# One accumulator per tile over all heads in the second layer's experts, with the next block's root mean square norm made in the same stage

**Profile.** One profiled execution on the slowest core, in us unless ns is written; L12 is line 12 of the kernel. 1 busy time (PEld: TensorE's weight loads), 2 busy tenths in 40 slices (PEclk: granted clock), 3 DMA queues, 4 the chain that ended last, 5 costly groups with the idle time before them and its releaser, 6 DMA issues. The chain is left out here.

```text
span 3577.4 us, 27648 instructions
## 1 busy us (share of the span) xinstructions
PE 2990.3 (84%) x8564; PEld 1480.3 (41%) x8564; DVE 1940.7 (54%) x5001; ACT 834.3 (23%) x2159; POOL 878.7 (25%) x773
## 2 busy tenths in 40 slices
PE   7988898888888888877778788888877698998898
PEld 3434543333333333333343544333333365554673
DVE  1254567777777777777740737777776523223101
ACT  0222312222222222222222512222222121222100
POOL 0000014444444444444410004444444100000000
PEclk8987899999999999999989899999999899998999
DMA  5252239999999999999952449999999634423342
GB/s 205 71 180 71 94 115 427 427 427 427 427 427 425 417 420 424 421 420 425 415 196 71 155 152 374 427 427 427 427 427 427 236 141 136 141 99 136 118 164 106
DMA packets 242859, 1024.11 MB, mean 286 GB/s; under 512 B 46582, under 2 KB 51190, under 8 KB 142342
## 3 DMA queue, kind: packets, MB, share of 16 engines
q0 software_dynamic: 110592, 805.36, 53.6%
q1 hardware_dynamic: 132120, 216.99, 17.5%
HBM read 1021.15 MB, written 1.13 MB: 286 GB/s over the span
## 5 line engine op out<-in xcount | busy, mean ns | idle before, releaser
L1630 PE MATMUL l_peer_experts_acc<-l_peer_experts_ring,l_peer_experts_diag 128*128 128x512 f32 x1840 | 866.6, 614 | 215.5 <-ACT l_peer_experts_diag L1689 215.4
L1850 DVE SCALAR_TENSOR_TENSOR l_peer_experts_ring<-l_peer_experts_ring,h_tiles 128x1024 f32<-128x1024 f32 x460 | 563.7, 1225 | 278.0 <-DMA l_peer_experts_ring<-in_expert_rows,l_peer_experts_picks 274.2
L1630 PE MATMUL l_peer_experts_acc<-weight_slots,l_peer_experts_diag 128*128 128x512 f32 x1232 | 584.2, 617 | 148.2 <-ACT l_peer_experts_diag L1689 148.0
L1557 POOL DMA_INDIRECT l_peer_experts_ring<-in_expert_rows,l_peer_experts_picks x460 | 527.4, 1147 | 620.2 <-PE l_peer_experts_acc L1630 545.7
L1557 POOL DMA_INDIRECT weight_slots<-in_expert_rows,l_peer_experts_picks x308 | 350.1, 1137 | 1263.6 <-DVE l_peer_experts_picks L1779 834.6
L1630 PEld LDWEIGHTS l_peer_experts_acc<-l_peer_experts_ring,l_peer_experts_diag 128*128 128x128 f32 x1840 | 340.6, 193 | 709.3 <-issue 410.1
L1850 DVE SCALAR_TENSOR_TENSOR weight_slots<-weight_slots,h_tiles 128x1024 f32<-128x1024 f32 x308 | 377.3, 1225 | 185.6 <-DMA weight_slots<-in_expert_rows,l_peer_experts_picks 182.8
L1630 PEld LDWEIGHTS l_peer_experts_acc<-weight_slots,l_peer_experts_diag 128*128 128x128 f32 x1232 | 229.5, 195 | 479.9 <-issue 280.6
L1682 ACT ACTIVATE l_peer_experts_gel<-l_peer_experts_dots 128x2 f32<-128x2 f32 x384 | 78.2, 204 | 1188.2 <-DVE l_peer_experts_ring L1850 713.7
L1689 ACT ACTIVATE l_peer_experts_diag<-const_ident,l_peer_experts_wgt 128x128 f32<-128x128 f32 x768 | 266.3, 394 | 237.0 <-DVE l_peer_experts_wgt L1796 219.7
L1582 PE MATMUL l_peer_experts_queries<-h_t,l_query_weights 128*128 128x512 f32 (+3 forms) x512 | 173.1, 479 | 0.0
(11 more groups left out here) (458 smaller groups left out, 3337.7 us busy)
## 6 DMA issues: line engine op xcount, KB each, us to landing
weight_slots<-in_w_mod SPq DMA_DIRECT2D x24, 2048.0 KB, 7.8
weight_slots<-in_w_in SPq DMA_DIRECT2D x20, 2048.0 KB, 7.6
l_query_weights<-query_weights SPq DMA_DIRECT2D x16, 1024.0 KB, 8.8
weight_slots<-in_w_mlp_up SPq DMA_DIRECT2D x8, 2048.0 KB, 7.8
weight_slots<-in_w_mlp_down SPq DMA_DIRECT2D x8, 2048.0 KB, 7.9
weight_slots<-in_gla_w_in SPq DMA_DIRECT2D x6, 2048.0 KB, 7.6
weight_slots<-in_ab_w_in SPq DMA_DIRECT2D x5, 2048.0 KB, 7.6
l_peer_experts_ring<-in_expert_rows,l_peer_experts_picks POOLq DMA_INDIRECT x460, 15.9
```

Of the source, the lines that this page charges most:

```text
L1557: pool.indirect_dma_start(rows(b, k, None), None, uv, bass.IndirectOffsetOnAxis(ap=picks[:, b % 4, k:k + 1], axis=0)).then_inc(landing(b, ...
L1630: ins = nc.tensor.matmul(acc[:, b % 2, c * BANK:(c + 1) * BANK], diag[:, k % DIAGS, :], row[:, c * BANK:(c + 1) * BANK], start=(k == 0), s ...
L1850: nc.vector.scalar_tensor_tensor(row, row, 1.0, h[:, tile_of(b), :], ALU.mult, ALU.mult, accum_out=dots[:, b % 2, k:k + 1]).then_inc(dotte ...
```

**Old kernel.**

| what | value |
|---|---|
| median time | 3578.86 us |
| the profiled execution's own time | 3579.23 us |
| its span | 3577.4 us |
| TensorE matmul busy | 2990.3 us, 84% |
| VectorE busy | 1940.7 us, 54% |
| ScalarE busy | 834.3 us, 23% |
| GpSimd busy | 878.7 us, 25% |
| expert rows gathered (software queue) | 805.36 MB, 53.6% of 16 engines' span |
| mean DMA rate | 286 GB/s |

**Computes.**

```python
def block(hb):                               # in _peer, tokens in chunks of 128
    ...
    act = jax.nn.gelu(jnp.einsum('td,thed->the', hb, u[eid]), approximate=False)
    return jnp.einsum('the,thed->td', g * act, v[eid])
...
    x = _layernorm(DEEPNORM_ALPHA * x + g2 * f_lat, ln_w[layer, 1], ln_b[layer, 1])
...
def second_block(x, norm_mix_g, w_in, ...):
    h = x
    hn = rms_norm(h, norm_mix_g[l])
    proj = jnp.einsum('bsd,de->bse', hn, w_in[l])
    ...
    h = h + jnp.einsum('bsd,de->bse', merged, w_out[l])
```

**Modification.** On the second layer alone (`kept`), each tile has one accumulator, which TensorE starts at head 0 and stops at head 7, and VectorE no longer adds it into `y` after each step; the layer norm's first product reads PSUM. The root mean square norm of the next block moves from a stage of its own into the end of the experts' stage: its gain row is loaded with the layer norm's rows, the first tile's squares are made ahead of the last wait, its scaled result between parts 3 and 4 of the second tile's layer norm, and the transposes use the PSUM of the queries. The two other gain rows are loaded at the start of `b_lru`. The transposed norm and one branch use parts of `h`, which is now kept through the second block.

```diff
-        self.sources = [row for _, row in gates] + list(ln)
+        self.sources = [row for _, row in gates] + list(ln) + ([rms.weight] if rms else [])
...
+    kept = group == 2 and n_groups == 1
...
                 for b in range(steps):
-                    if b > 1:
+                    if b > 1 and not kept:
                         pe.wait_ge(sum_taken, b - 1)
...
-                                                   start=(k == 0), stop=(k == TOPK - 1))
+                                                   start=(k == 0 and (not kept or head_of(b) == 0)),
+                                                   stop=(k == TOPK - 1 and (not kept or head_of(b) == HEADS - 1)))
...
+                if norm.rms:
+                    for tile in range(group):
+                        turn(tile)
...
+                def rms_root(tile):
+                    act.wait_ge(squared, tile + 1)
+                    nc.scalar.activation(rms_rstd[:, tile:tile + 1], squares[:, tile:tile + 1], ACT.Sqrt).then_inc(root_done, 1)
+                def copy_turned(tile):
+                    for half in range(2):
+                        act.wait_ge(turned, 2 * tile + half + 1)
+                        nc.scalar.activation(norm.rms.out_t[:, 4 * half:4 * half + 4, tile * P:(tile + 1) * P],
+                                             q_ps[:, half, :].rearrange("p (c t) -> p c t", t=P), ACT.Copy).then_inc(emptied, 1)
...
+                if norm.rms:
+                    rms_root(0)
                 root(group - 1)
...
+                if norm.rms:
+                    copy_turned(0)
+                    rms_root(1)
+                    copy_turned(1)
...
+                        if kept:
+                            dve.wait_ge(added, (steps - group + tile + 1) * TOPK // 2)
+                            mark(nc.vector.tensor_tensor(yt, acc[:, tile, :], norm.gate(wq_slots, tile), ALU.mult))
+                            return
...
+                def rms_squares(tile):
+                    xt, one = x[:, tile, :], squares[:, tile:tile + 1]
+                    dve.wait_ge(chain, links)
+                    mark(nc.vector.scalar_tensor_tensor(y[:, tile, :], xt, 1.0, xt, ALU.mult, ALU.mult, accum_out=one))
+                    dve.wait_ge(chain, links)
+                    nc.vector.tensor_scalar(one, one, 1.0 / D, EPS2, ALU.mult, ALU.add).then_inc(squared, 1)
+                def rms_scale(tile):
+                    one = rms_rstd[:, tile:tile + 1]
+                    dve.wait_ge(root_done, tile + 1)
+                    mark(nc.vector.reciprocal(one, one))
+                    dve.wait_ge(chain, links)
+                    nc.vector.scalar_tensor_tensor(norm.rms.out[:, tile, :], x[:, tile, :], one, norm.row(wq_slots, norm.n_rows), ALU.mult, ALU.mult).then_inc(made, 1)
...
-                        if k == 4 and b:
+                        if k == 4 and b and not kept:
                             take(b - 1)
...
-                take(steps - 1)
+                if norm.rms:
+                    rms_squares(0)
+                if not kept:
+                    take(steps - 1)
                 for part in range(7):
+                    if norm.rms and part == 4:
+                        rms_scale(0)
                     normalise(group - 1, part)
+                if norm.rms:
+                    rms_squares(1)
+                    rms_scale(1)
...
-        stage_rms(nc, "b_rms1", x, norm_rows[:, 0, :], hn, ident, out_t=h_t, loads=loads)
...
-                        Linear("b_xb", h_t, tiles, xr, feature=True),
+                        Linear("b_xb", h_t, tiles, xr, feature=True, early=([], loads)),
```

More of the change, by code:

```diff
@@ L1409, with __init__ @@
 class LastNorm:
-    def __init__(self, gates, ln, mods=(), mod_of=()):
-        self.sources = [row for _, row in gates] + list(ln)
+    def __init__(self, gates, ln, mods=(), mod_of=(), rms=None):
+        self.rms = rms
+        self.sources = [row for _, row in gates] + list(ln) + ([rms.weight] if rms else [])
         self.gate_of = {tile: i for i, (tiles, _) in enumerate(gates) for tile in tiles}
         self.mods, self.mod_of = mods, mod_of
-        self.n_rows = len(self.sources)
+        self.n_rows = len(gates) + 2
     def row(self, buffer, i):
@@ L1433, in bias, with __init__ @@
         return self.row(buffer, self.n_rows - 1)
+class Rms:
+    def __init__(self, weight, out, out_t):
+        self.weight, self.out, self.out_t = weight, out, out_t
 def stage_peer(nc, name, h, h_t, group, n_groups, wq, wq_slots, wq_loaded, wq_before, k_t, uv, iota, ident, layer, y, slots, landed, before0, x, norm, weights, q):
@@ L1501, in stage_peer @@
         mod_cols = st.sb("ln_mod_cols", [P, max(1, len(norm.mods)), 2, KC])
-        rows_loaded, mods_loaded, var_ready, std_ready, made, turned, emptied = (
-            st.sem(f"ln_{n}") for n in ("rows_loaded", "mods_loaded", "var_ready", "std_ready", "made", "turned", "emptied"))
+        rows_loaded, mods_loaded, var_ready, std_ready, made, turned, emptied, squared, root_done = (
+            st.sem(f"ln_{n}") for n in ("rows_loaded", "mods_loaded", "var_ready", "std_ready", "made", "turned", "emptied", "squared", "root_done"))
+        squares = st.sb("ln_squares", [P, group])
+        rms_rstd = st.sb("ln_rms_rstd", [P, group])
         names = ("dotted added scored scores_read chosen gelu_done soft_in soft_out w_ready diag_ready sum_taken "
@@ L1601, in turn @@
                 def turn(tile):
+                    source = norm.rms.out if norm.rms else x
                     pe.wait_ge(made, tile + 1)
@@ L1610, in turn @@
                             at = (4 * half + c) * P
-                            last = nc.tensor.transpose(q_ps[:, half, c * P:(c + 1) * P], x[:, tile, at:at + P], ident)
+                            last = nc.tensor.transpose(q_ps[:, half, c * P:(c + 1) * P], source[:, tile, at:at + P], ident)
                         last.then_inc(turned, 1)
                 for b in range(steps):
-                    if b > 1:
+                    if b > 1 and not kept:
                         pe.wait_ge(sum_taken, b - 1)
@@ L1812, in normalise @@
                         if tile == 0:
-                            dve.wait_ge(rows_loaded, 16 * norm.n_rows)
+                            dve.wait_ge(rows_loaded, 16 * len(norm.sources))
+                        if kept:
+                            dve.wait_ge(added, (steps - group + tile + 1) * TOPK // 2)
+                            mark(nc.vector.tensor_tensor(yt, acc[:, tile, :], norm.gate(wq_slots, tile), ALU.mult))
+                            return
                         dve.wait_ge(sum_taken, steps - group + tile + 1)
@@ L1835, in normalise @@
                         mark(nc.vector.tensor_tensor(xt, xt, norm.weight(wq_slots), ALU.mult))
+                    elif part == 6 and norm.rms:
+                        mark(nc.vector.tensor_tensor(xt, xt, norm.bias(wq_slots), ALU.add))
                     elif part == 6:
                         nc.vector.tensor_tensor(xt, xt, norm.bias(wq_slots), ALU.add).then_inc(made, 1)
+                def rms_squares(tile):
[10 more added lines that the diff above has]
+                    nc.vector.scalar_tensor_tensor(norm.rms.out[:, tile, :], x[:, tile, :], one, norm.row(wq_slots, norm.n_rows), ALU.mult, ALU.mult).then_inc(made, 1)
                 for step in range(2):
@@ L2779, in mixer_c, with second_block @@
                      turned_out=(gated, hc, h_t, consts["ident"][:, :]))
-def second_block(nc, weights, consts, a, x, hn, out):
+def second_block(nc, weights, consts, a, x, hn, out, h_t, spare):
     ident = consts["ident"][:, :]
@@ L2790, in second_block @@
         sb = buffers(nc, ctx)
-        h_t = sb("b_h_t", [P, KC, SEQ])
-        norm_rows = sb("b_rms_rows", [P, 3, D])
-        loads = [(norm_rows[:, i, :], g.partition_broadcast(P)) for i, g in enumerate((a["norm_mix_g_2"][0], a["norm_mlp_g_2"][0], a["final_norm_g_2"]))]
-        stage_rms(nc, "b_rms1", x, norm_rows[:, 0, :], hn, ident, out_t=h_t, loads=loads)
+        norm_rows = sb("b_rms_rows", [P, 2, D])
+        loads = [(norm_rows[:, i, :], g.partition_broadcast(P)) for i, g in enumerate((a["norm_mlp_g_2"][0], a["final_norm_g_2"]))]
         with ExitStack() as ctx2:
-            branches = [buffers(nc, ctx2)(f"b_branch{i}", [P, LT, D]) for i in range(3)]
+            branches = [spare] + [buffers(nc, ctx2)(f"b_branch{i}", [P, LT, D]) for i in range(1, 3)]
             with ExitStack() as c:
@@ L2866, in second_block @@
             stage_linear(nc, "b_out", weights, h_t, tiles, branches[0])
-            stage_rms(nc, "b_rms2", x, norm_rows[:, 1, :], hn, ident, added=branches[0], out_t=h_t)
+            stage_rms(nc, "b_rms2", x, norm_rows[:, 0, :], hn, ident, added=branches[0], out_t=h_t)
         with ExitStack() as c:
@@ L2876, in second_block @@
                 Linear("b_mlp2", up, tiles, down, ready=lambda pe, t, b: pe.wait_ge(squared, 2 * b + 2))])
```

(9 more changed lines are left out.)

**Outcome.** The edit hardly moved the run time (-0.19%).

| what | before | after |
|---|---|---|
| median time | 3578.0 us (19 runs) | 3570.51 us (19 runs) |
| ratio to the kernel before, 95% interval | | 0.9981 (0.9975 to 0.9988) |
| the profiled execution's own time, its span | 3579.23, 3577.4 us | 3575.18, 3573.4 us |
| VectorE busy | 1940.7 us | 1924.0 us |
| end of the last expert matmul to the start of the first projection matmul | 26.36 us | 17.42 us |

What follows compares the result with a forecast made beforehand. The prediction took expert-row transfers (427 GB/s) to bound the experts' body and placed the gain in the tail: -8.9 us there plus 1.2 us for the extra row, net -7.7 us, giving 3571 us, range 3564 to 3577.

Steps and rivals of the forecast that it cites:

- The experts' body is bound by the row transfers: Second layer's experts: DMA engines full at 427 GB/s, so adds vanishing from VectorE only lengthen its wait; counted as nothing.
- The tail's sum: Last expert matmul's release to first projection matmul: 26.4 us before, 17.5 us after, 8.9 less.
- layer norm without the take and with the first tile's scale: In the tail: layer norm falls from 9.3 to 8.1 us, and the first tile's scale adds 1.4 us.
- squares: In the tail: the second tile's squares take 1.4 us; the first tile's hide in waits.
- root and reciprocal: In the tail: the second tile's root and reciprocal take 0.5 us.
- scale: In the tail: the second tile's scale takes 1.3 us.
- transposes and copy: In the tail: eight transposes, half of 3.67 us, with the last copy, take 2.4 us.
- boundary: End of the tail: a stage boundary that clears two more semaphores takes 2.4 us.
- The moved gain row: In the experts' body: one more broadcast row (0.5 MB) loaded through full queues costs 1.2 us.
- The way to end slower: At the projections: two broadcast rows delay the next weight tile 7.8 us, cancelling the gain, about 3580 us; over 2% slower: 0.02.
- The clause that a shorter gap may give back a microsecond or two of TensorE's clock: First projections run below full clock after the gap; a shorter gap may return a microsecond or two of that.
- The accumulators' term: In the tail: the layer norm runs without the take, the last accumulator add, saving 1.2 us.

**Why the prediction was right, and where it missed.**

The main cause, shown: the tail, from the last expert matmul to the next block's first projection, shrank from 26.36 to 17.42 us, by 8.94. Of this, 7.68 us come from the root mean square norm, which no longer waits there for gain rows and is no longer a stage of its own, and 1.26 us from the take, the last addition of an accumulator into `y`, which is gone. With the norm moved alone and the accumulators left as they were, the kernel took 3570.7 us, as the whole change did (3570.51), where the kernel before had 3578.7 and 3578.0 us beside them.

- The experts' body is bound by the row transfers, so the adds that vanish from VectorE are worth nothing there: held. VectorE's busy time fell by 16.7 us and its wait for rows grew by 17.9. With the accumulators kept and the norm left where it was, the gathers kept their pace: 83.97 against 83.92 us over the same 32 gathers.
- The tail's sum, 17.5 us where it was 26.4: held, at 17.42. By its terms: layer norm without the take and with the first tile's scale 9.06 us (9.5 forecast, since the root of the layer norm ran under that scale), squares 1.41 (1.4), root and reciprocal 0.44 (0.5), scale 1.29 (1.3), transposes and copy 2.60 (2.4), boundary 2.49 (2.4); the rest are gaps of about 0.05 us between instructions. The layer norm came out shorter and the transposes longer than forecast, and these misses nearly cancel.
- The moved gain row costs 1.2 us in the full queues: held. It cost 1.3 us over the 32 gathers around it (85.23 us, where the kernel before took 83.92), and 1.24 us from the first of them to the last expert matmul (262.06 where it was 260.82); with eight more such rows loaded in the body the same gathers took another 10.0 us longer. The Trainium skill, in "DMA: Bandwidth & Descriptors", section "Queues, rings and completion order", says that each DMA engine takes turns between its queues packet by packet. This trace agrees in so far as the rows, on a hardware queue, took about their bytes' time from the gathers, which are on the software queue: 1.25 us for 0.5 MB at 427 GB/s. The order of the packets no run here shows.
- The way to end slower, that two broadcast rows now loaded at the start of the projections hold up the next weight tile by 7.8 us: did not come. (With 7.8 and 1.2 us against 8.9 the prediction's own terms give 3579 us, where it says about 3580.) The second row landed 6.7 us after its issue at 2842.04 us, so at about 2848.7, and the next weight tile was issued only at 2857.80, when the first projection tile was done. The stretch from the first projection tile's end to the end of the kernel took 715.6 us after and 716.1 us before.
- The clause that a shorter gap may give back a microsecond or two of TensorE's clock: not borne out. The first weight tile of the projections took 16.09 us at 0.87 of the clock after the change and 16.08 us at 0.87 before. The granted clock fell to half in the gap and came back about 4 us after the first projection, in both. A second profile of the kernel before had 17.10 us, the kernel with the norm moved alone had 15.58 and that with eight more rows loaded in the body 16.29, so that a smaller gain of this kind is neither shown nor excluded. Over eight profiles of six kernels that tile took 14.1 to 17.1 us, and the length of the tail does not order it: 17.0 us after a tail of 21.3, 14.1 after 25.2, 16.1 after 17.4.
- The accumulators' term, one take of 1.2 us in the tail: right for the tail (25.20 and 25.27 us with the accumulators kept and the norm not moved, where the kernel before had 26.36 and 26.61), but not the whole of what they do alone. That kernel was 4.4 and 3.2 us faster by medians in two sets of runs, and both its profiles show the first projection tile at full clock (14.1 us). In the whole change this does not appear, and by medians the two parts' gains do not add: 8.0 us for the norm alone (interval 5.0 to 11.5) and 3.2 to 4.4 for the accumulators alone, against 7.5 together. What brings the clock back earlier there is not settled.

The size: 8.94 less 1.3 is 7.6 us, forecast 7.7, measured 7.5. That these agree to 0.1 us is partly luck: the measured interval is 4.3 to 8.9 us, and the first projection tile alone took 16.08 and 17.10 us in two executions of the kernel before.

Of the tail's gain, loading the gain row early accounts for 5.10 us (with that alone the kernel took 3574.39 us, 4.3 less than before) and the take for 1.26. The 2.58 us that remain are put down to the merged stage, which hides the first tile's norm under other work and has one boundary less; no run took these two apart. The old stage waited for three gain rows, and in the profile of the kernel before its own had landed about 3 us ahead of the last: waiting for that one alone might have given part of the 5.10 us without any move, which no run tried.

**What to carry to other kernels.**

A short stage between two busy ones is best read as one stretch, from the last instruction of the one before to the first of the one behind: here 26 us, in which TensorE worked 3.7. Ask first whether it waits for more than it reads, then what it waits for that could have been loaded earlier, and charge that load at the rate of the stage into which it moves. Work taken off an engine that waits for transfers can come back as waiting: here 16.7 us of work came back as 17.9.

**What the runs showed of the hardware.**

TensorE's granted clock fell to half of its rate, from 2.4 to 1.2 GHz, within 2 to 5 us of the last expert matmul, in all eight profiles. It came back at very different points: about 2 us before the first projection in both profiles with only the accumulators kept, during the sixteen transposes, 3 to 4.5 us after it with the norm moved, 5.9 us after it with only the gain row early, 4 and 6 us after it in the two of the kernel before. For the first weight tile that is a spread of 3.0 us (14.08 to 17.10), as large as some of the gains looked for here. The Trainium skill, in "TensorE: Matmul & The Clock Gate", part 1, has an idle level of 1.2 GHz and a busy level of 2.4 GHz, set by how busy TensorE has been of late. The windows here agree on the two levels, with 0.50 and 1.00 but for the slices in which the clock switched.
